# A gate projection moved behind two levels of a chunked scan, and one product moved to GpSimd

## The edit

The group g01 goes from ahead of levels 0 and 1 to behind them, behind oh and Ks0, on TensorE, VectorE and ScalarE. oh is computed head by head: 16 matmuls with 8 columns in place of 8 with 16. In Us the values are put on the diagonal instead of the keys (Vsel, made by GpSimd in two products), so that 4 matmuls with 512 columns replace 16 with 128. Some operations of VectorE and ScalarE change their order: the low parts of the attention output, the gate of g04 and, in the part that normalizes the heads, weight splits, gates and the last heads' outputs.

```diff
@@ -285,8 +285,7 @@
     narrow.update(groups[wide:])
 
     groups.extend(["Vt0", "Vt1", "D0", "D1", "Ot"])
-    lin("g01")
-    between = (["oh", "Ks0"], ["P00", "Us0"], ["Ks1", "g02", "os0"], ["P01", "Us1"], ["g03", "os1"], ["P02"], ["g04"])
+    between = (["oh", "Ks0", "g01"], ["P00", "Us0"], ["Ks1", "g02", "os0"], ["P01", "Us1"], ["g03", "os1"], ["P02"], ["g04"])
     for n, names in enumerate(between):
         groups.extend([f"L{2 * n}", f"L{2 * n + 1}"])
         for name in names:
@@ -558,8 +557,8 @@
         kbts = [sb(f"kbt{p}", [128, 4, 128]) for p in range(2)]
         assert cursor[0] <= after_ring
         cursor[0] -= 2 * 4096 + 2 * 2048
-        Ksel = sb("Ksel", [8, DEC, 128])
-        cursor[0] -= 4096
+        Vsel = sb("Vsel", [8, 2, DEC, 128])
+        cursor[0] -= 2 * 4096
         ATs = [sb(f"AT{p}", [128, 2, 4, 128]) for p in range(2)]
         cursor[0] = after_ring
         dds = [sb(f"dd{i}", [128, TP]) for i in range(3)]
@@ -1079,6 +1078,9 @@
                         r = slice(64 * e, 64 * e + 64)
                         ins = dve.tensor_copy(ysm[r, :, :], src[r, e, :, :])
                     ins.then_inc(*mark("dve_evac", "free oh"))
+                    for k in range(2):
+                        rows = brl[0][:, 2 * k:2 * k + 2, 0:TP]
+                        lo(f"ha{k}", [(rows, rows.bitcast(F32), brh[0][:, 2 * k:2 * k + 2, 0:TP])])
                     lo("ysm", [(brl[0][:, :, TP:T], ysm[:, :, :], brh[0][:, :, TP:T])])
 
                 def sample_state(p):
@@ -1093,13 +1095,6 @@
                                                        ALU.mult, ALU.add)
                     ins.then_inc(*mark("dve_evac", f"free Us{p}"))
 
-                def keys_by_sample(p):
-                    dve.wait_ge(*upto(f"free Ks{p}"))
-                    if p:
-                        dve.wait_ge(*upto("pe Us0"))
-                    dve.tensor_tensor(Ksel[:, :, :], kvs[:, 0, :].unsqueeze(1).broadcast_to([8, 8, 128]),
-                                      ident[0:8, 0:8].unsqueeze(2).broadcast_to([8, 8, 128]), ALU.mult).then_inc(*mark("value_ready", f"Ksel {p}"))
-
                 def near(i):
 
                     p, n = i % 2, i // 2
@@ -1118,28 +1113,22 @@
                     dve.tensor_tensor(ATd[p][:, :, :, :], pair(f"D{p}", 128).rearrange("p a (c t) -> p a c t", c=4),
                                       lev[:, 5, :].unsqueeze(1).unsqueeze(1).broadcast_to([128, 2, 4, 32]), ALU.mult).then_inc(*mark("dve_evac", f"free D{p}"))
                 evac("Ot", OT[:, :, :].rearrange("p a b -> p (a b)"), bank("Ot")[:, 0:256])
-                weights(si["g01"])
-                for k in range(2):
-                    rows = brl[0][:, 2 * k:2 * k + 2, 0:TP]
-                    lo(f"ha{k}", [(rows, rows.bitcast(F32), brh[0][:, 2 * k:2 * k + 2, 0:TP])])
-                gate(0, 1)
                 for n in range(7):
                     if n < 5:
                         near(2 * n)
                         near(2 * n + 1)
-                    if n == 0:
-                        sample_output()
                     for i in (2 * n + 4, 2 * n + 5):
                         decayed(i)
                         if i + 3 < 16:
                             difference(i + 3)
                     if n == 0:
-                        keys_by_sample(0)
+                        sample_output()
+                        weights(si["g01"])
+                        gate(0, 1)
                     elif n == 1:
                         gated(0)
                         sample_state(0)
                     elif n == 2:
-                        keys_by_sample(1)
                         weights(si["g02"])
                         gate(0, 2)
                     elif n == 3:
@@ -1150,7 +1139,7 @@
                         gate(0, 3)
                     elif n == 5:
                         gated(2)
-                    elif n == 6:
+                    else:
                         weights(si["g04"])
                         gate(0, 4)
                 for p in range(2):
@@ -1203,22 +1192,23 @@
                 gate(0, 5)
                 gated(4)
                 head_variances(0)
+                weights(si["g06"])
                 head_roots(0)
                 ys = [head_output(0, e) for e in range(2)]
-                weights(si["g06"])
                 for e in range(2):
                     head_low(0, e, ys[e])
                 gate(0, 6)
+                weights(si["P05"])
                 head_variances(1)
-                weights(si["P05"])
-                head_roots(1)
-                ys = [head_output(1, e) for e in range(2)]
                 merged(0, 5)
                 weights(si["g07"])
+                head_roots(1)
+                ys = [head_output(1, 0)]
+                gate(0, 7)
+                weights(si["P06"])
+                ys.append(head_output(1, 1))
                 for e in range(2):
                     head_low(1, e, ys[e])
-                gate(0, 7)
-                weights(si["P06"])
                 gated(6)
                 gated(7)
                 for m in range(2):
@@ -1616,17 +1606,17 @@
                     act.activation(Vts[p][:, :, :, :].rearrange("p (a c) v w -> p a (c v w)", a=2), pair(f"Vt{p}", 512), ACT.Copy).then_inc(*mark("act_evac", f"free Vt{p}"))
                 for n in range(7):
                     weights(si[("g01", "P00", "g02", "P01", "g03", "P02", "g04")[n]])
+                    for i in (2 * n + 7, 2 * n + 8):
+                        if i < 18:
+                            decays(i)
                     if n == 0:
                         for k in range(2):
                             rows = brl[0][:, 2 * k:2 * k + 2, 0:TP].bitcast(F32)
                             hi(f"ha{k}", [(brh[0][:, 2 * k:2 * k + 2, 0:TP], rows)], ["ha back"])
-                        gate(0, 1)
                         hi("ysm", [(brh[0][:, :, TP:T], ysm[:, :, :])], ["free oh"])
                         sample_keys(0)
-                    for i in (2 * n + 7, 2 * n + 8):
-                        if i < 18:
-                            decays(i)
-                    if n == 2:
+                        gate(0, 1)
+                    elif n == 2:
                         sample_keys(1)
                         gate(0, 2)
                         sample_read(0)
@@ -1637,9 +1627,9 @@
                         far(10)
                         far(11)
                     elif n == 6:
+                        gate(0, 4)
                         far(12)
                         far(13)
-                        gate(0, 4)
                 for p in range(2):
                     collected(p)
                 weights(si["P03"])
@@ -1652,13 +1642,12 @@
                 head_squares(1)
                 weights(si["g06"])
                 head_high(0)
+                gate(0, 6)
                 weights(si["P05"])
                 head_guesses(1)
-                gate(0, 6)
-                weights(si["g07"])
-                head_high(1)
                 gate(0, 7)
                 weights(si["P06"])
+                head_high(1)
                 weights(si["P07"])
                 gate(2, 0)
                 gate(2, 1)
@@ -2107,11 +2096,11 @@
                     begin("oh")
                     pe.wait_ge(*upto("free Ot"))
                     pe.wait_ge(*upto("ld wuvf"))
-                    for m in range(4):
+                    for h in range(8):
                         for k in range(2):
-                            x = OT[:, k, :].rearrange("p (j x g h) -> p x h g j", j=4, x=2, g=2)[:, 0, 2 * m:2 * m + 2, :, :]
-                            ins = pe.matmul(bank("oh")[:, 16 * m:16 * m + 16].rearrange("p (e g j) -> p e g j", e=2, g=2),
-                                            wuvf[:, k, 128 * m:128 * m + 128], x, start=k == 0, stop=k == 1)
+                            x = OT[:, k, :].rearrange("p (j r) -> p r j", j=4)[:, h:16:8, :]
+                            ins = pe.matmul(bank("oh")[:, 8 * h:8 * h + 8].rearrange("p (g j) -> p g j", g=2),
+                                            wuvf[:, k, 128 * (h // 2):128 * (h // 2) + 128], x, start=k == 0, stop=k == 1)
                     ins.then_inc(*mark("group_ready", "pe oh"))
 
                 def level(i):
@@ -2139,12 +2128,12 @@
 
                 def sample_update(p):
                     begin(f"Us{p}")
-                    pe.wait_ge(*upto(f"Ksel {p}"))
-                    for q in range(8):
-                        for e in range(2):
-                            r = slice(64 * e, 64 * e + 64)
-                            ins = pe.matmul(bank(f"Us{p}", q // 4)[r, 128 * (q % 4):128 * (q % 4) + 128], Ksel[:, q, r],
-                                            kvs[:, 1 + e, :], start=True, stop=True)
+                    pe.wait_ge(*upto(f"Vsel {p}"))
+                    for e in range(2):
+                        r = slice(64 * e, 64 * e + 64)
+                        for b in range(2):
```

(11 more changed lines are left out.)

## The computation

```python
def gla_recurrent(q, k, v, logf, S0):
    def step(S, inp):
        qt, kt, vt, ft = inp
        S = jnp.exp(ft)[..., None] * S + kt[..., :, None] * vt[..., None, :]
        return S, jnp.einsum('bhk,bhkv->bhv', qt, S)
    ...
def merge_and_ffn(x, h_a, h_b, h_c, gate, p):
    ...
    mix = (gates[:, :, 0] * (h_a @ p['w_pa'])
           + gates[:, :, 1] * (h_b @ p['w_pb'])
           + gates[:, :, 2] * (h_c @ p['w_pc']))
    x = x + mix @ p['w_o']
```

## Baseline

| what | value |
|---|---|
| median of 3 runs | 2199.27 us (2194.09 to 2200.45) |
| the profiled execution: its own time, its span | 2200.45 us, 2198.5 us |
| mean granted TensorE clock over the span | 0.977 |
| busy: TensorE, VectorE, ScalarE, GpSimd | 2109.3, 1051.8, 705.5, 298.5 us |
| share of the chain that ended last: TensorE, VectorE | 80%, 8% |
| GpSimd product of 128x520 f32, mean of one | 1362 ns |
| VectorE product that makes Ksel, 8x1024 f32 | 1.21 us |

### One profiled run, no edit

How to read it: one execution, slowest core, us unless ns; L and a number is a source line. 1 busy time by engine, 2 the same in 40 slices (tenths; PEclk the granted TensorE clock), 3 DMA queues, 4 the chain that set the end, 5 groups by cost and what they waited for, 6 DMA issues and landing times.

```text
span 2198.5 us, 50483 instructions
## 1 busy us (share of the span) xinstructions
PE 2109.3 (96%) x21336; PEld 1978.9 (90%) x21336; DVE 1051.8 (48%) x1621; ACT 705.5 (32%) x1077; POOL 298.5 (14%) x534
## 2 busy tenths in 40 slices
PE   8999998999999999999999999988899999999997
PEld 7887887778999999999998888867799999999997
DVE  5666522246656544443357654232656564444323
ACT  4444213134423322222234431141444333222221
POOL 0102444530000000000001034445100000000000
PEclk9999999998999999999999999999989999999999
DMA  5216897982133222222342378889623323322222
GB/s 214 72 57 193 296 299 254 331 271 68 61 127 106 90 94 90 94 92 89 98 143 80 101 244 275 296 277 304 201 73 103 102 87 97 97 88 96 89 90 73
DMA packets 164823, 324.98 MB, mean 148 GB/s; under 512 B 24451, under 2 KB 102582, under 8 KB 164086
## 3 DMA queue, kind: packets, MB, share of 16 engines
q10 hardware_dynamic: 47520, 149.97, 21.1%
q1 hardware_dynamic: 92502, 100.44, 14.0%
q0 software_dynamic: 24576, 71.34, 9.7%
HBM read 309.58 MB, written 12.08 MB: 146 GB/s over the span
## 4 chain that ended last, share of the span: by engine, by line
PE 80%; DVE 8%; DMA 5%; issue 3%; ACT 2%; SPq 1%; ACTq 0%; POOLq 0%; POOL 0%; DVEq 0%
PE PS L1738 23%; PE PS L1740 22%; PE PS L1739 22%; DMA vpg<-in_cache_vals 3%; PE PS L1976 2%; DMA kpg<-in_cache_keys 2%; PE PS L2006 2%; DVE wl L667 2%; PE PS L1789 1%; PE PS L1981 1%; PE PS L1775 1%; ACT P L1427 1%; DVE P L835 1%; PE PS L2156 1%; DVE PTl L674 1%
## 5 line engine op out<-in xcount | busy, mean ns | idle before, releaser
L1738 PE MATMUL PS<-hh,wh 128*128 128x260 f32 x3072 | 883.4, 288 | 7.2 <-DVE S L1091 4.0
L1740 PE MATMUL PS<-hl,wh 128*128 128x260 f32 x3072 | 871.7, 284 | 0.0
L1739 PE MATMUL PS<-hh,wl 128*128 128x260 f32 x3072 | 870.8, 283 | 0.0
L1738 PEld LDWEIGHTS PS<-hh,wh 128*128 128x128 f32 x3072 | 582.7, 190 | 22.1 <-issue 11.8
L1740 PEld LDWEIGHTS PS<-hl,wh 128*128 128x128 f32 x3072 | 582.8, 190 | 0.0
L1739 PEld LDWEIGHTS PS<-hh,wl 128*128 128x128 f32 x3072 | 582.4, 190 | 0.2
L667 DVE TENSOR_TENSOR wl<-raw,wh 128x1024 fp32r<-128x1024 f32 (+3 forms) x330 | 364.3, 1105 | 327.8 <-ACT wh L1331 327.5
L1331 ACT ACTIVATE wh<-raw 128x1024 fp32r<-128x1024 f32 (+3 forms) x330 | 309.2, 939 | 494.6 <-PE PS L1740 493.8
L1738 PE MATMUL PS<-fh,wh 128*128 128x260 f32 x704 | 198.9, 283 | 0.0
L1740 PE MATMUL PS<-fl,wh 128*128 128x260 f32 x704 | 198.8, 282 | 0.0
L1739 PE MATMUL PS<-fh,wl 128*128 128x260 f32 x704 | 198.6, 282 | 0.0
(11 more groups left out here) (327 smaller groups left out, 3034.6 us busy)
## 6 DMA issues: line engine op xcount, KB each, us to landing
raw<-in_wpack ACTq DMA_DIRECT2D x242, 512.0 KB, 3.4
kpg<-in_cache_keys SPq DMA_DIRECT2D x256, 144.0 KB, 4.3
vpg<-in_cache_vals SPq DMA_DIRECT2D x256, 128.0 KB, 4.2
vpg<-in_cache_vals POOLq DMA_DIRECT2D x256, 128.0 KB, 4.8
kpg<-in_cache_keys POOLq DMA_DIRECT2D x208, 144.0 KB, 4.0
raw<-in_wpack ACTq DMA_DIRECT2D x48, 256.0 KB, 2.8
raw<-in_wpack ACTq DMA_DIRECT2D x16, 384.0 KB, 3.0
kx_most<-in_cache_keys POOLq DMA_DIRECT2D x42, 144.0 KB, 4.5
```

What stands on the lines that cost most here:

```text
L1738: pe.matmul(out, w[0], x[0], start=first, stop=False)
L1739: pe.matmul(out, w[1], x[0], start=False, stop=False)
L1740: return pe.matmul(out, w[0], x[1], start=False, stop=last)
```

## A guess before measuring

TensorE was taken as the bound, served late by VectorE. Terms -5.6 + 3.8 + 1.8 came to about zero, with perhaps 4 us back from the clock; predicted 2195 us, range 2185 to 2206.

## Measured

The edit cost 1.1% of the run time.

The changed kernel took 2223.32 us (median of 4 runs, 2212.53 to 2230.38); before it was 2199.2 us (2194.09 to 2200.45). The ratio is 1.011, with a 95% interval of 1.0064 to 1.0155: about 24 us slower. The profiled execution took 2219.32 us, with a span of 2217.6 us.

A forecast was written before the change was run, and what follows sets the result against it.

The forecast's parts named there:

- about 2.8 of 3.2 us of waits per layer come back: TensorE's waits for sample state, merged product and weight split: VectorE's level work moves under g01; 5.6 us gained in all.
- its wait of 0.6 us for a weight split: In the head stage, TensorE's 0.6 us wait, counted among about 3.2 us of waits per layer.
- the doubled oh costs 1.9 us more per layer: oh on TensorE: twice as many instructions, paced by loaded weights, cost about 1.9 us more, 3.8 us in two layers.
- the state update Us takes 2.4 us: Us on TensorE: equal halves in succession lose part of the overlap; 2.4 us in place of 1.96, 1.8 us more over four.
- the clock gives back 4 us: TensorE's granted clock: fewer idle places return perhaps 2 us per layer, unless small matrices ahead of g01 lower it.
- the strongest way to the other side: Small matrices ahead of g01 put it at the lower clock, old drops stay: 3 to 4 us per layer, giving 2206 us.
- GpSimd's products take about 5.4 us and are covered: GpSimd's two products per half take about 5.4 us, covered by g01, levels and P00.

## Review

### Why the prediction was wrong

The forecast was 2195 us, about no change; the kernel took 2223.32 us, 24 us more. The main cause, by what undoing it gave back: three parts of the change, none of which is the move of the gate projection g01 itself. They are the new order of VectorE and ScalarE in the head stage (the part that normalizes the heads), the doubling of oh (16 matmuls of 8 columns in place of 8 of 16), and ScalarE's gate of g04 ahead of its copies of levels 12 and 13. With these three put back together the kernel took 2197.64 us, 1.0002 of before (0.9981 to 1.0024). In the traces, both layers added, the head stage's new order cost 9.3 us, the doubled oh in the new order 8.8 us, and the gate ahead of ScalarE's copies, which were not put back alone, 3.9 us.

- **The forecast that about 2.8 of 3.2 us of waits per layer come back.** Half right, and it left out what would be new. The wait for the sample state fell from 2.0 to 0.6 and 0.9 us, and the 0.6 us for the merged product went. But new waits stand beside them: 2.5 and 3.1 us inside levels 0 and 1, 1.6 us at Kt (the transposes of the decayed keys), 2.7 us in the head stage.
- **The head stage, which entered the forecast only with its wait of 0.6 us for a weight split, as part of that gain.** This step failed by sign. The new order cost 4.6 us per layer. The weight split of g06, put ahead of the first head pair's roots, held VectorE for 7.04 us, since ScalarE rounds that slab only after it has read the second pair's outputs; the gate of g06 was read late, TensorE stood 2.67 us, and its clock fell after that. With the head stage alone put back the kernel took 2209.49 us, 1.0053 of before in place of 1.011.
- **ScalarE's new order, which was not priced.** With the sigmoid of g04's gate ahead of the copies of levels 12 and 13, ScalarE stood 5.34 us for VectorE's part of that gate, and Kt waited 1.64 us for its bank, 2.0 us per layer with what followed.
- **The forecast that the doubled oh costs 1.9 us more per layer.** The count was right (twice the instructions, and 8 columns take as long as 16), the clock was not. At full clock, where g01 was put back ahead of the levels, oh took 3.74 us, 1.8 us more than before, as priced; in the changed kernel it took 6.99 us, 5.0 us more. Doubled alone on the kernel before, it took 5.01 and 4.56 us, so the fall of the clock does not need the new order. With oh alone put back the opening (from the transposes of the values to the gate projection g02) was 8.8 us shorter over both layers and the kernel took 2212.42 us, 1.008 of before.
- **The forecast that the state update Us takes 2.4 us, since equal halves follow each other.** A small miss: it took 1.94 us, 1.96 before.
- **The forecast that the clock gives back 4 us, unless the run of small matrices lowers it ahead of g01.** The condition came true, and the gain did not show. The low stretch moved to oh and g01; the stage behind g02 was 2.6 us per layer shorter, no more than it varies between the layers of one execution. In the two profiled executions the mean clock over the span is 0.977 alike, but over all executions it was 0.971 to 0.977 with the change and 0.977 to 0.982 before: it fell. This was the strongest way to the other side that the prediction named, at 3 to 4 us per layer; the opening lost 7.1 and 7.5 us. What was missed is that the run also starves: TensorE stood 2.48 and 3.06 us inside the levels. A shorter wait of this kind, 0.91 us, stood in the trace before and was left out of the sum.
- **The forecast that GpSimd's products take about 5.4 us and are covered.** They took 5.0 and 3.7 us, and were covered in the changed kernel. That they block VectorE was not priced: two operations of 0.42 us took 2.00 and 2.11 us when g01 was put back ahead, TensorE then waited 3.26 us in place of 0.6, and that kernel still took 2219.18 us, 1.0103 of before. So the product on GpSimd costs time unless g01 stands behind the levels. Whether g01's move would gain with the keys still made by VectorE was not tried; the two moves together give nothing that can be measured.

What the wait inside the levels is, the traces suggest but don't prove. It stands at a fixed place of the program, whatever the time: behind the 123rd matmul of levels 0 and 1 in layer 0 in the changed kernel, and in the same place with oh alone or the head stage alone put back. With oh back, layer 0 has 16 matmuls fewer, and in layer 1 the place comes 15 matmuls later. A shorter wait stands behind the 126th matmul of D (the diagonal blocks, just ahead of the levels), so that about 127 matmuls and as many weight loads lie between the two. The timeline of TensorE in the changed kernel, layer 0:

```profile
485.69 0.22 PE L2175 MATMUL PS<-gq,gk 64*32 64x32 f32 x2 [0.34 <-issue]
485.84 0.44 PE L1778 MATMUL PS<-ident,Oacc 128*128 128x128 f32 x2
486.20 1.30 PE L2117 MATMUL PS<-zz 64*32 64x32 f32 x123
489.99 0.32 PE L2117 MATMUL PS<-zz 64*32 64x32 f32 x5 [2.48 <-issue]
```

In the profile of the changed kernel the queue of instructions moved 168 packets and 2.75 MB, 16.4 KB each:

```profile
q8 instruction: 168, 2.75, 0.5%
```

Read together, this suggests that instructions come in blocks, that the short matmuls use one up in under 2 us, and that where two such runs follow each other the next block isn't there yet. With oh put between the runs the longest wait of this kind there was 0.58 us. The Trainium skill, page "Runtime: NRT & Kernel Launch", section "Instruction fetch mechanics", says that an engine's instructions are refilled in blocks of 16 KiB, 256 instructions, and that crossing a block is mostly hidden. The trace agrees with the size (16.4 KB per packet, some 254 instructions between the two waits) and, if the wait is such a crossing, not with the hiding: here it cost 2.2 to 3.1 us. How far the weight loads on the same DMA engines delay it was not tried.

Whether the wait lowers the clock, or the small matrices do, is settled in part: with the doubled oh ahead of the levels the long wait was gone and oh still ran at the lower level in layer 1 (6.50 us). So the wait isn't needed for it. With oh back at 16 columns, though, the clock fell in the opening only in or behind the long wait, and there the two were not separated.

### What to carry to other kernels

A gate or a weight split that is put ahead of other work on VectorE or ScalarE brings along everything that its own producer waits for: follow that producer's order before moving it. A dense projection between two runs of small matrices can do more than its own work: with g01 there the levels behind it ran without the wait of 2.2 to 3.1 us, and with oh at 16 columns the clock stayed up through both runs. A change made of five moves is priced as five changes: here three small ones cost 22 us in the traces, and the one that looked like the point of it was worth nothing that could be measured.

### What the runs showed of the hardware

- Matmuls of 8 columns kept TensorE busy without a gap, and the granted clock still fell to the 1.2 GHz level during them or right after: with oh alone doubled, oh took 5.01 us in layer 0 and 4.56 us in layer 1 (3.74 us at full clock), and the dense product behind it started at the lower level.
- Where a second run of 128 short matmuls followed a first, each some 1.3 us long with its weight loads, TensorE stood 2.2 to 3.1 us at a fixed place of the program. That this is the next block of instructions is likely and not proven.
- A VectorE operation with two SBUF inputs, 0.42 us elsewhere, took 2.00 and 2.11 us, about as long as the GpSimd product beside it.
